# Reordering the hand-over between heads in a differential attention kernel

**Profiler page.** How to read it: one execution, slowest core, us unless ns; L and a number is a source line. 1 busy time by engine, 2 the same in 40 slices (tenths; PEclk the granted TensorE clock), 3 DMA queues, 4 the chain that set the end, 5 groups by cost and what they waited for, 6 DMA issues and landing times.

```text
span 1493.1 us, 24502 instructions
## 1 busy us (share of the span) xinstructions
PE 1303.6 (87%) x8748; PEld 1129.9 (76%) x8748; DVE 994.8 (67%) x1472; ACT 725.5 (49%) x1261; POOL 306.3 (21%) x167
## 2 busy tenths in 40 slices
PE   7789989999999999999999978989279999999700
PEld 3488879989898998989899866778268887888500
DVE  1333446577575766757667565685759998999579
ACT  1334324454454544545445454222238888999512
POOL 1422211111111111111111024454211111111050
PEclk9999989999999999999999989999569999999955
DMA  9687333223331322323232443362167998557393
GB/s 318 183 276 238 114 101 92 70 81 100 91 109 54 107 81 84 106 84 88 83 87 86 118 126 101 114 219 106 42 240 272 344 328 306 197 197 253 128 290 135
DMA packets 210978, 229.40 MB, mean 154 GB/s; under 512 B 17942, under 2 KB 184794, under 8 KB 210747
## 3 DMA queue, kind: packets, MB, share of 16 engines
q1 hardware_dynamic: 195627, 173.39, 37.1%
q0 software_dynamic: 6976, 25.23, 5.3%
q10 hardware_dynamic: 8280, 29.51, 4.9%
HBM read 173.06 MB, written 46.79 MB: 147 GB/s over the span
## 4 chain that ended last, share of the span: by engine, by line
PE 73%; DVE 12%; DMA 5%; ACT 4%; issue 3%; SPq 2%; POOL 1%; ACTq 0%; DVEq 0%; POOLq 0%
PE AB L982 10%; PE AB L983 10%; PE AB L986 10%; PE S L909 5%; PE S L911 5%; PE S L910 5%; PE S L1078 4%; ACT F L1448 3%; PE T L1104 2%; PE T L1166 2%; DMA F<-in_w_e_up 2%; PE OB L909 2%; ACT R L1448 1%; PE OB L910 1%; PE OB L911 1%
## 5 line engine op out<-in xcount | busy, mean ns | idle before, releaser
L1448 ACT ACTIVATE R<-F 128x1024 fp32r<-128x1024 f32 (+4 forms) x305 | 292.8, 1006 | 96.2 <-DVE F L2002 46.1
L982 PE MATMUL AB<-R 128*128 128x344 f32 x960 | 316.5, 334 | 0.0
L983 PE MATMUL AB<-R 128*128 128x344 f32 x960 | 305.2, 322 | 0.0
L2523 POOL TENSOR_TENSOR R<-F,R 128x1024 fp32r<-128x1024 f32 x40 | 99.8, 2495 | 586.3 <-ACT R L1448 586.3
L909 PE MATMUL S<-R 128*128 128x512 f32 x480 | 193.5, 403 | 1.9 <-ACT F L1448 1.6
L911 PE MATMUL S<-R 128*128 128x512 f32 x480 | 189.1, 394 | 0.0
L910 PE MATMUL S<-R 128*128 128x512 f32 x480 | 189.0, 394 | 0.0
L982 PEld LDWEIGHTS AB<-R 128*128 128x128 f32 x960 | 182.5, 190 | 3.4 <-issue 3.2
L983 PEld LDWEIGHTS AB<-R 128*128 128x128 f32 x960 | 182.7, 190 | 1.7 <-issue 1.7
L986 PE MATMUL AB<-R 128*128 128x344 f32 x960 | 171.8, 321 | 0.0
L1448 ACT ACTIVATE F<-AB 128x344 f32<-128x344 f32 (+1 forms) x126 | 56.1, 447 | 206.1 <-PE AB L986 205.3
(11 more groups left out here) (273 smaller groups left out, 2406.6 us busy)
## 6 DMA issues: line engine op xcount, KB each, us to landing
F<-in_w_ada SPq DMA_DIRECT2D x24, 1024.0 KB
F<-in_w_in SPq DMA_DIRECT2D x44, 512.0 KB, 4.1
F<-in_w_e_gate SPq DMA_DIRECT2D x16, 1024.0 KB, 5.7
F<-in_w_e_up SPq DMA_DIRECT2D x16, 1024.0 KB, 10.9
F<-in_w_e_down SPq DMA_DIRECT2D x16, 1024.0 KB, 9.3
y_d<-F ACTq DMA_DIRECT2D x32, 512.0 KB
out<-F SPq DMA_DIRECT2D x24, 512.0 KB, 4.1
F<-F SPq DMA_DIRECT2D x192, 43.0 KB, 1.9
```

The costliest lines, as they stand in the source:

```text
L982: mm(bank[:, 0:PIECE], whl[b][0][:, k, :], x[1][:, k, :], start=(k == 0), stop=False)
L983: mm(bank[:, 0:PIECE], whl[b][0][:, k, :], x[0][:, k, :], start=False, stop=False)
L1448: return nc.scalar.activation(out, in_, func, **kw)
L2523: nc.gpsimd.tensor_tensor(whl[c % 2][1], wraw2[c % 2], whl[c % 2][0].bitcast(F32), ALU.subtract).then_inc(w_lo.sem, 1)
```

**Starting point.**

| what | value |
|---|---|
| median of 3 runs | 1494.66 us (1493.4 to 1495.3) |
| the profiled execution: time, span | 1495.3 us, 1493.1 us |
| TensorE, VectorE, ScalarE, GpSimd busy | 87%, 67%, 49%, 21% |
| 546 to 638 us (92 us): TensorE, VectorE, ScalarE, GpSimd busy | 91.12, 62.04, 43.17, 12.57 us |
| granted TensorE clock, 270 to 822 us | 1.00 |
| 270 to 826 us: TensorE's waits for the low half of the weights | 3.8 us in 6 waits, longest 0.6 |

**Reference program.**

```python
for i in query blocks of 128, for each of 8 heads:
    sc = q_i @ k.T * HEAD_DIM ** -0.5          # two maps m = 0, 1 of 64 dims each
    sc = where(k_pos <= q_pos, sc, -inf)
    p = softmax(sc)
    w = p[:, :, 0] - lam * p[:, :, 1]
    out = w @ v                                 # v has 128 dims
```

**Modification.** In step 0, TensorE runs turn 6 of the head before ahead of the first projection piece, product 6 and turn 7 right behind that piece, and the first two transposes of keys and values behind those. In the last head product 7 now stands ahead of the last three transposes, as in the others. ScalarE and VectorE follow the order: weights 6 come ahead of the exponentials and of the combination, weights 7 ahead of the rows. In step 6, VectorE combines between weights 3 and weights 4 and no longer behind both.

```diff
@@ TensorE, step 0 @@
                 if i == 0:
-                    filler()
                     if h:
                         turn(h - 1, 6)
-                    kv_rows(h, 0)
-                    kv_rows(h, 1)
+                    filler()
                     if h:
                         product(h - 1, 6)
                         turn(h - 1, 7)
-                    filler()
-                    if h < H - 1:
-                        if h:
-                            product(h - 1, 7)
-                        for n in range(2, 5):
-                            kv_rows(h, n)
-                    else:
-                        for n in range(2, 5):
-                            kv_rows(h, n)
+                    kv_rows(h, 0)
+                    kv_rows(h, 1)
+                    filler()
+                    if h:
                         product(h - 1, 7)
+                    for n in range(2, 5):
+                        kv_rows(h, n)
@@ ScalarE, step 0 @@
                 if i == 0:
-                    exps(h, i)
                     if h:
                         weights(h - 1, 6)
-                    filler()
+                    exps(h, i)
+                    filler()
+                    if h:
+                        weights(h - 1, 7)
                     rows(h, 0)
                     rows(h, 1)
-                    if h:
-                        weights(h - 1, 7)
                     filler()
@@ VectorE, steps 0 and 6 @@
                 if i == 0:
+                    if h:
+                        weights(h - 1, 6)
                     combine(h, i)
                     if h:
-                        weights(h - 1, 6)
                         weights(h - 1, 7)
...
                 if i == 6:
                     weights(h, 3)
+                    combine(h, i)
                     weights(h, 4)
-                    combine(h, i)
                     pool_gate(h, 1)
```

**Outcome.** The kernel now needs 0.70% more time.

The changed kernel took 1506.15 us (median of 4 runs, 1502.25 to 1507.38), the kernel before 1494.98 us. The ratio is 1.0070, with a 95% interval of 1.0055 to 1.0085: slower by some 11 us.

A forecast was written before the change was run, and what follows sets the result against it. TensorE was taken to set the time in the heads. 1494.7 + 2 (step 0, seven heads) + 1 (last head), with a little for step 6, gave 1498 us, range 1493 to 1508; faster 0.10, same 0.40, slower 0.50.

The forecast's parts named there:

- the likeliest case: Whole kernel: a net loss in seven heads, a loss in the last head and a little for step 6, 1498 us.
- TensorE bounds the heads: In the heads TensorE sets the time, busy for 91.12 of 92 us, so only its few stalls can be won.
- The stall at product 6: Step 0: the 0.63 us wait for low weights goes, worth about 0.7 us a head in the matmul starts.
- a new one comes at turn 6: Step 0: turn 6, behind the scores, waits for ScalarE's copy of the sample's column, a new stall of 1.0 us.
- The net of +0.3 us a head: Step 0: new stall of 1.0 us less about 0.7 removed, in each of seven heads, +2 us.
- Step 6: Combination ahead of weights 4: ends near 541.4, weights 4 ready before product 4 at 543.00; a little added to the sum.
- The case for no loss: New stall at turn 6 no longer than the one removed and step 6 hidden: 1495 us.
- the last head: The final product loses three sets of transposes as cover: about +1 us.
- the bad case: Step 6: GpSimd's subtraction goes first, VectorE stands till 542.65; TensorE loses 1.4 us in seven heads, 10 us, about 1508.

**Why the prediction had the mechanisms right and the likeliest case wrong.**

The main cause of the loss is the swap in step 6: VectorE's combination, put ahead of the low half of weights 4, meets GpSimd's subtraction there and stands still. Its last operation took 3.38 us where it takes 1.15, and product 4 on TensorE, which sets the time, waited 1.09 us in each of heads 0 to 6: 7.6 us. With this swap alone the kernel was slower by a ratio of 1.0057; with the rest of the change alone the ratio was 1.0005, with an interval of 0.9992 to 1.0017, so no change can be told. With the whole change, but GpSimd's subtraction held until weights 4 were done, the 1.15 us came back, the wait went, and the ratio was 0.9990.

The prediction named 1498 us as likeliest, in a range of 1493 to 1508, and 1506.15 us was measured. Point by point:

- TensorE bounds the heads, so a stall of TensorE is what counts: right. The period of a head rose from 90.51 to 91.73 us, at a granted clock of 1.00 before and after, and its idle time in 92 us from 0.88 to 2.14.
- The stall at product 6 goes, and a new one comes at turn 6, which may not touch its bank before ScalarE has copied the sample's column: right. The wait removed was 0.63 us and the new one 0.80. The net of +0.3 us a head was put too high: with the new step 0 alone the period rose by 0.07 us, from 90.51 to 90.58. The new stall was sized right: TensorE's first work behind the scores started 0.99 us later (1.72 us behind the sample column's transposition, not 0.73), where 1.0 was forecast. The removed one was put too low: from the start of the two sets of transposes to product 6 it had been 1.67 us (564.01 to 565.68), and with the new step 0 the work behind these two sets starts 0.79 us after them. So the stall was worth some 0.9 us and not 0.7.
- Turn 6 waits because ScalarE does a 1.05 us split ahead of that 0.17 us copy. With the copy ahead of the split the wait vanished, the period fell to 89.63 us and the ratio to 0.9962. So the gain that the change was after existed, 0.88 us a head, and the order on ScalarE swallowed it.
- Step 6 was the step that failed. The likeliest case let VectorE's last operation run ahead of GpSimd's subtraction and gave step 6 "a little". The prediction had seen that both become ready at the same moment, and it carried the other outcome as a case of its own: 1.4 us in each of seven heads, 10 us, about 1508. That case came: with the swap alone the period rose by 1.16 us, where 1.4 was forecast. The two starts stood 0.02 to 0.03 us apart, and in each of seven heads VectorE's operation was the one that stood. A coin that falls the same way every time is not a small risk spread over heads: it is one outcome of some 8 us, and the sum should have weighed it as that.
- The case for no loss, with the new stall no longer than the old and step 6 hidden, came close to true with GpSimd held back: 1493.94 us, beside 1496.17 for the kernel before. The new stall was still 0.80 us there, but step 6 was hidden.
- About 1 us was put down to the last head, where product 7 loses three sets of transposes as cover: the right kind of loss, put too high. Product 7 waits 0.54 us there with the new step 0, and did not wait before. From the sample column's transposition to the scores of step 4, all at a granted clock of 1.00, the last head took 33.29 us and 32.61 before; with the new step 0 alone it was 33.31, and with the swap in step 6 alone 32.61. So this loss is 0.68 us. The whole of the last head was 80.54 us and 79.01 before, but 78.94 with GpSimd held back and 81.53 with the new step 0 alone, and the granted clock in the seventh 10 us of it was between 0.54 and 0.83 in these runs. What its second half adds can't be told.

Added up, the swap (1.16 us in seven heads), the new step 0 (0.07 us in six) and the last head (0.68 us) come to 9.2 of some 11 us. Where the rest lies stays open; the runs of the changed kernel lie up to 5 us apart. That the time came within 2 us of the 1508 of the bad case is in part luck, as that case has 10, 2 and 1 us for these 8.1, 0.4 and 0.7.

Why VectorE stands still: by the Trainium skill, page "SBUF — State Buffer", section "Who interferes with whom", VectorE and GpSimd share a pair of ports under an exclusive lock, and a VectorE operation with two inputs in SBUF contends with a GpSimd operation that reads SBUF. The trace agrees: the operation with two such inputs ended 0.95 us after GpSimd's had, a little under its own 1.15. In the kernel before GpSimd's subtraction ran for 2.40 us from 540.25, and these are two of VectorE's operations in that time:

```profile
540.62 0.69 DVE L2131 TENSOR_TENSOR R<-T,R 128x512 fp32r<-128x512 f32 x1 [3.34 <-ACT R L1448]
...
541.42 1.24 DVE L2117 TENSOR_TENSOR sm<-sm 128x1 f32<-128x1 f32 x1
```

The low half of weights 4, which reads one input from a PSUM bank, took its usual 0.69 us. The second operation belongs to the combination, has only 128x1 elements and both inputs in SBUF, and ended at 542.66, just behind GpSimd's at 542.65; in the changed kernel, ahead of GpSimd's start, it took 0.16. So the meeting could be seen in the kernel before: it already held the combination for about 1 us, and no product waited for that.

**What to carry to other kernels.**

When a change moves VectorE work to another place, look at what GpSimd runs at that moment, and look beyond the free time on VectorE: 2.4 us of a foreign operation can stand in the middle of a sequence that fits by its own durations. Where two starts fall within some hundredths of a microsecond of each other in a loop, price the bad order in full for every turn, or take the meeting away with a wait on the engine that has slack, which here cost nothing (period 90.36 us). And a wait that is moved from one operation to the next brings nothing until the engine that it waits for is reordered as well: with one 0.17 us copy put ahead of a 1.05 us split, the new order at the start of a head went from a loss of 0.07 us a head to a gain of 0.88.

**What the runs showed of the hardware that was not expected.**

When two operations of VectorE and GpSimd start within some hundredths of a microsecond, the recorded starts do not tell which one will stand. In step 6 of the changed kernel VectorE's operation is recorded 0.03 us ahead of GpSimd's and still was the one to stand. In step 4 of the same head the same two operations, VectorE's with 640 columns in place of 896, start 0.15 us apart, and there GpSimd's was the one to grow; the timelines of VectorE and GpSimd after:

```profile
529.63 0.88 DVE L2122 SCALAR_TENSOR_TENSOR F<-F,sm 128x640 f32<-128x640 f32 x1
...
529.78 3.01 POOL L2519 TENSOR_TENSOR R<-F,R 128x1024 fp32r<-128x1024 f32 x1 [14.74 <-ACT R L1443]
```

VectorE's 0.88 us is untouched, and GpSimd's subtraction is 0.61 us longer than its 2.40. Where between 0.03 and 0.15 us the order turns, and whether the lead alone decides it, was not tried.
